# Blended queue ranks, paired out projections, pre-added squares and a new sample update in a two-layer decoder step

## The diff under test

`arrange` no longer ranks operations by the place at which they were recorded but by that place times 130 ns minus the longest way from the operation to the end of the program. The out projections of two heads are accumulated in one bank of PSUM before the residual add, so that heads 0 and 1 are projected beside head 2, and heads 2 and 3 at the end of the layer. In five of the norms, and for two blocks of the final norm, GpSimd adds the squares of the eight tiles up before a single matmul with the ones. For a sample unit, one matmul with a selecting matrix spreads the value row over the partitions, VectorE multiplies and adds with the key as its scalar in two parts, and ScalarE applies the decay in a pass of its own; the masked keys go away. Two small operations of the group norm move from VectorE to GpSimd.

```diff
-        idx = {o: i for i, o in enumerate(self.order)}
         users = {o: [] for o in self.order}
         left = {}
         at = {}
             at[o] = 0.0
             for d in o.deps:
                 users[d].append(o)
+        way = {}
+        for o in reversed(self.order):
+            own = o.cost * DMA_BYTE + 3000.0 if o.is_dma else o.cost + LAG[o.eng]
+            way[o] = own + max([way[u] for u in users[o]], default=0.0)
+        rank = sorted(range(len(self.order)), key=lambda i: i * STEP - way[self.order[i]])
+        idx = {self.order[i]: k for k, i in enumerate(rank)}
...
-        kmask = [SB("kmask%d" % i, [128, 4, 256], BF16) for i in range(2)]
-        kdS = [SB("kdS%d" % i, [128, 256], BF16) for i in range(4)]
+        sel = SB("sel", [128, 16, 128], BF16)
+        ksf = SB("ksf", [128, 4, 2, 16], F32)
...
+                    if h == 2:
+                        wl.append(('out', w_out[0], 4096))
+                        wl.append(('out', w_out[1], 4096))
                     win(h, 2)
-                    if h:
-                        wl.append(('out', w_out[h - 1], 4096))
                     if h < 3:
                         win(h + 1, 0)
                         win(h + 1, 1)
+                wl.append(('out', w_out[2], 4096))
                 wl.append(('out', w_out[3], 4096))
...
+        accA = (aff[:].rearrange("p a b -> p (a b)"), ['aff'])
+        accB = (SB("accb", [128, BW], F32), ['accb'])
+        def square_sum(T, c, c0, n, acc):
+            a, ak = acc[0][:, 0:n], acc[1]
+            if c == 0:
+                aact(a, T.f(c, c0, n), ACT.Square, T.fk(c, c0, n), ak)
+                return None
+            o, ok = square(T, c, c0, n, 'act', sqR.next())
+            if c < 7:
+                tt('pool', a, a, o, ALU.add, ak + ok, ak)
+                return None
+            return a, o, ak + ok
+        def last_sum(x, out, outk):
+            tt('pool', out, x[0], x[1], ALU.add, x[2], outk)
+        def rms_stats(c0, n, tiles=range(8)):
             bank = SX
             pb, pk = bank.take()
-            for c in range(8):
-                mm(pb[:, 0:n], onesb[:], xn[:, c, c0:c0 + n], c == 0, c == 7, ['onesb'] + xk(c, c0, n), [pk])
+            for c in tiles:
+                mm(pb[:, 0:n], onesb[:], xn[:, c, c0:c0 + n], c == tiles[0], c == tiles[-1], ['onesb'] + xk(c, c0, n), [pk])
...
                 def sq_mm(lo):
                     def go():
-                        if lo == 0:
-                            box['ps'] = SX.take()
-                        pb, pk = box['ps']
-                        for c in range(lo, lo + 4):
-                            o, ok = box[c]
-                            mm(pb[:, 0:n], onesb[:], o, c == 0, c == 7, ['onesb'] + ok, [pk])
-                        if lo == 4:
-                            box['r'] = rms_root(pb, pk, n)
-                            SX.free()
+                        pb, pk = SX.take()
+                        o, ok = sqR.next()
+                        last_sum(box['x'], o[:, 0:n], [ok])
+                        mm(pb[:, 0:n], onesb[:], o[:, 0:n], True, True, ['onesb', ok], [pk])
+                        box['r'] = rms_root(pb, pk, n)
+                        SX.free()
                     return go
                 def sq(lo):
                     def go():
                         for c in range(lo, lo + 4):
-                            box[c] = square(B, c, c0, n, 'act', sqR.next())
+                            box['x'] = square_sum(B, c, c0, n, accB)
                     return go
-                steps.extend([sq(0), sq_mm(0), sq(4), sq_mm(4)])
+                steps.extend([sq(0), sq(4), sq_mm(4)])
...
-        def norm_after(T, wcol, tag):
+        def norm_after(T, wcol, tag, acc=None):
             def after(m, b, c0, n):
+                if acc is not None:
+                    x = square_sum(T, m, c0, n, acc)
+                    if m == 7:
+                        last_sum(x, xn[:, 0, c0:c0 + n], xk(0, c0, n))
+                        norm_soon(T, wcol, b, c0, n, tag, [0])
+                    return
...
-            dve(lambda h: h.tensor_scalar(out=s[0:n, 8:9], in0=s[0:n, 7:8], scalar1=EPS, scalar2=None, op0=ALU.add), [sk], [sk], 150)
+            P.op('pool', lambda h: h.tensor_scalar(out=s[0:n, 8:9], in0=s[0:n, 7:8], scalar1=EPS, scalar2=None, op0=ALU.add),
+                 reads=[sk], writes=[sk], cost=230)
             tt('pool', s[0:n, 8:9], s[0:n, 8:9], mhalf[0:n, 0:1], ALU.pow, [sk, 'mhalf'], [sk])
+            P.op('pool', lambda h: h.tensor_scalar(out=s[0:n, 9:10], in0=s[0:n, 6:7], scalar1=s[0:n, 8:9], scalar2=-1.0,
+                                                   op0=ALU.mult, op1=ALU.mult), reads=[sk], writes=[sk], cost=260)
             return s, sk
         def gn_on(po, pok, n, s, sk):
-            stt(s[0:n, 9:10], s[0:n, 6:7], -1.0, s[0:n, 8:9], ALU.mult, ALU.mult, [sk], [sk])
...
-            def out_step(h, wv, wk, m, b, c0, n):
+            def out_step(h, wo, m, b, c0, n):
                 def go():
                     for t in range(8):
                         t0 = off + 128 * t
                         if t0 < c0 + n and c0 < t0 + 128:
-                            assert gated.get((h, t)), (h, t, b)
+                            assert gated.get((h, t)) and gated.get((h + 1, t)), (h, t, b)
                     bank = mainR.next()[0]
                     pb, pk = bank.take()
-                    for e4 in range(4):
-                        gap, gk = g_ap(h, e4, c0, n)
-                        mm(pb[:, 0:n], wv[:, e4, m * 128:(m + 1) * 128], gap, e4 == 0, e4 == 3, wk + gk, [pk])
+                    for i in range(2):
+                        wv = wo[i][0].rearrange("p (k n) -> p k n", k=4)
+                        for e4 in range(4):
+                            gap, gk = g_ap(h + i, e4, c0, n)
+                            mm(pb[:, 0:n], wv[:, e4, m * 128:(m + 1) * 128], gap, i == 0 and e4 == 0, i == 1 and e4 == 3,
+                               wo[i][1] + gk, [pk])
                     hadd(T, m, c0, n, pb, pk)
                     bank.free()
-                    if h == 3:
+                    if h == 2:
                         after(m, b, c0, n)
-                S.main(4 * n, go)
+                S.main(8 * n, go)
...
+                    R, c_, _ = qt(h, 2)
+                    k2 = R.bf(c_).rearrange("p (k n) -> p k n", k=2)[:, :, 0:16]
+                    aact(ksf[:, h, :, :], k2, ACT.Copy, R.bk(c_, 0, 0, 16) + R.bk(c_, 1, 0, 16), [('ksf', h)], scale=1.0 / gam[h])
...
+            def out_block(h, wo, b):
+                for (bb, c0, n) in obl:
+                    if bb == b:
+                        for m in range(8):
+                            out_step(h, wo, m, b, c0, n)
+            def main_g(h):
+                wo = [wget('out'), wget('out')] if h == 2 else None
                 wg = wget('in')
                 wgv = wg[0].rearrange("p (k n) -> p k n", k=8)
-                gs = [(m, b, c0, n) for (b, c0, n) in qbl for m in range(4)]
-                outs = []
-                if with_out:
-                    wo = wget('out')
-                    wov = wo[0].rearrange("p (k n) -> p k n", k=4)
-                    outs = [(m, b, c0, n) for (b, c0, n) in obl for m in range(8)]
-                if h == 3:
-                    for x in gs:
-                        g_step(h, wgv, wg[1], *x)
-                    wrel(wg[2])
-                    for x in outs:
-                        out_step(h - 1, wov, wo[1], *x)
-                else:
-                    k = 0
-                    for i, x in enumerate(gs):
-                        g_step(h, wgv, wg[1], *x)
-                        for y in outs[2 * i:2 * i + 2]:
-                            out_step(h - 1, wov, wo[1], *y)
-                    wrel(wg[2])
-                if with_out:
-                    wrel(wo[2])
+                for (b, c0, n) in qbl:
+                    if wo:
+                        out_block(0, wo, b)
+                    for m in range(4):
+                        g_step(h, wgv, wg[1], m, b, c0, n)
+                if wo:
+                    wrel(wo[0][2])
+                    wrel(wo[1][2])
+                wrel(wg[2])
             main_qkv(0)
...
-                span = gcost + (ocost if h else 0) + (vcost if h < 3 else 0)
-                strm = S.add(chunk_steps(h), 0.97 * span)
-                main_g(h, h > 0)
+                span = gcost + (2 * ocost if h == 2 else 0) + (vcost if h < 3 else 0)
+                strm = S.add(chunk_steps(h), 0.97 * span if h < 3 else 2.2 * span)
+                main_g(h)
                 if h < 3:
                     main_qkv(h + 1)
                 S.finish(strm)
-            wo = wget('out')
-            wov = wo[0].rearrange("p (k n) -> p k n", k=4)
-            for (b, c0, n) in obl:
-                for m in range(8):
-                    out_step(3, wov, wo[1], m, b, c0, n)
-            wrel(wo[2])
```

(87 more changed lines are left out.)

1 line of the change is left out of this document (removed).

## What the kernel has to compute

```python
def swiglu(x, w_gate, w_up, w_down):
    return (jax.nn.silu(x @ w_gate) * (x @ w_up)) @ w_down

def ret_chunk(q, k, v, s0, log_g):
    # S_t = gamma * S_{t-1} + k_t^T v_t ;  o_t = q_t S_t
    ...
    scores = jnp.einsum('bihd,bjhd->bhij', q, k) * dmask
    o = jnp.einsum('bhij,bjhe->bihe', scores, v)
    o = o + jnp.einsum('bihd,bhde->bihe', q, s0.astype(q.dtype)) * cross[None, :, :, None]
    s_new = (jnp.exp(c * log_g)[None, :, None, None].astype(s0.dtype) * s0
             + jnp.einsum('bjhd,bjhe->bhde', k * kdec[None, :, :, None], v).astype(s0.dtype))

def retention_mix(xn, pos, s0, log_g, w_in, gn_w, gn_b, w_out, chunked):
    proj = xn @ w_in
    q, k, v, g = jnp.split(proj, [D_MODEL, 2 * D_MODEL, 4 * D_MODEL], axis=-1)
    ...   # rotary on q and k; chunks of 128 rows for the prompt, one step for the sample
    on = ((of - mu) * lax.rsqrt(var + EPS)).reshape(b, t, RET_HEADS * RET_VDIM)
    on = (on * gn_w + gn_b)
    return (jax.nn.silu(g) * on) @ w_out, s

def trunk(h, pos, pool_prev, ret_prev, chunked):
    for i in range(DEPTH):
        xn = rmsnorm(h, norm_mix[i])
        ...   # layer 0: pooling mixer, layer 1: retention_mix
        h = h + mix
        h = h + swiglu(rmsnorm(h, norm_ffn[i]), w_ffn_gate[i], w_ffn_up[i], w_ffn_down[i])
    return rmsnorm(h, norm_final), jnp.stack(new_pool), jnp.stack(new_ret)
```

## The kernel as it stood

| of the profiled execution | before |
|---|---|
| its own time, us | 1733.19 |
| span of the slowest core (of all: 1726.8 to 1731.6), us | 1731.6 |
| TensorE matmul busy, us (share) | 1657.4 (96%) |
| VectorE busy, us (share) | 990.0 (57%) |
| ScalarE busy, us (share) | 581.9 (34%) |
| GpSimd busy, us (share) | 401.7 (23%) |
| granted TensorE clock, mean of the slowest core | 0.988 |

### Profiler output for the unedited kernel

One profiled execution on the slowest core, in us unless ns is written; L12 is line 12 of the kernel. 1 busy time (PEld: TensorE's weight loads), 2 busy tenths in 40 slices (PEclk: granted clock), 3 DMA queues, 4 the chain that ended last, 5 costly groups with the idle time before them and its releaser, 6 DMA issues.

```text
span 1731.6 us, 32565 instructions; the slowest of 8 cores (1726.8 to 1731.6 us)
## 1 busy us (share of the span) xinstructions
PE 1657.4 (96%) x11128; PEld 1061.3 (61%) x11128; DVE 990.0 (57%) x1868; ACT 581.9 (34%) x1060; POOL 401.7 (23%) x578
## 2 busy tenths in 40 slices
PE   6899999999999979999999999999999997999996
PEld 5566666555565546666666666665565654566665
DVE  4732222857766888788383464356776778422226
ACT  3521012244443453422343432342533444220122
POOL 3000000146657511011000000003656562000000
PEclk9999999999999989999999999999999999999998
DMA  8515434242334377678967998854234441343422
GB/s 182 120 26 97 83 70 80 50 74 58 66 62 81 68 198 196 184 177 188 234 170 175 247 235 215 229 159 72 52 81 94 71 86 37 62 86 64 81 41 99
DMA packets 55744, 201.32 MB, mean 116 GB/s; under 512 B 6688, under 2 KB 21024, under 8 KB 45840
## 3 DMA queue, kind: packets, MB, share of 16 engines
q0 software_dynamic: 15840, 103.82, 35.9%
q1 hardware_dynamic: 39600, 95.07, 16.1%
q10 hardware_dynamic: 144, 0.35, 0.1%
HBM read 256.69 MB, written 47.25 MB: 176 GB/s over the span
## 4 chain that ended last, share of the span: by engine, by line
PE 91%; DVE 5%; issue 2%; ACT 1%; POOL 1%; DMA 0%; DVEq 0%; ACTq 0%; POOLq 0%
PE pb L585 80%; PE po L585 4%; PE psU L585 3%; PE sx L585 3%; DVE xn L597 1%; PE sx L589 1%; DVE rstd L678 1%; DVE hB L597 1%; DVE hA L594 1%; DVE hB L594 0%; DVE stt L1034 0%; DVE stt L597 0%; DVE aff L594 0%; DMA cf_sb<-cf 0%; POOL hC L594 0%
## 5 line engine op out<-in xcount | busy, mean ns | idle before, releaser
L585 PE MATMUL pb<-xn,wring 128*128 128x352 bf16 (+3 forms) x5856 | 897.4, 309 | 8.3 <-DVE hB L594 4.9
L585 PEld LDWEIGHTS pb<-xn,wring 128*128 128x128 bf16 x5856 | 568.5, 98 | 301.0 <-issue 9.3
L585 PE MATMUL pb<-hC,wring 128*128 128x352 bf16 (+4 forms) x2576 | 392.2, 306 | 16.1 <-DVE hB L594 10.6
L594 DVE TENSOR_TENSOR hC<-pb,sg 128x352 bf16<-128x352 f32 (+3 forms) x270 | 136.9, 508 | 379.3 <-PE pb L585 361.5
L585 PEld LDWEIGHTS pb<-hC,wring 128*128 128x128 bf16 x2576 | 246.3, 98 | 141.0 <-issue 22.5
L605 ACT ACTIVATE sg<-pb 128x352 bf16<-128x352 f32 (+3 forms) x270 | 121.5, 452 | 521.8 <-PE pb L585 502.5
L597 DVE SCALAR_TENSOR_TENSOR U<-U,psU 128x1024 f32<-128x1024 f32 x128 | 155.4, 1214 | 33.3 <-PE psU L585 16.0
L594 DVE TENSOR_TENSOR hB<-pb,hB 128x352 f32<-128x352 f32 (+4 forms) x200 | 96.3, 498 | 91.4 <-PE pb L585 87.8
L120 POOL DMA_DIRECT2D wring<-w_gu x44 | 24.4, 555 | 484.2 <-PE pb L585 423.7
L594 DVE TENSOR_TENSOR hA<-pb,hA 128x352 f32<-128x352 f32 (+1 forms) x192 | 95.4, 511 | 70.1 <-PE pb L585 68.6
L585 PE MATMUL pb<-wring,xn 128*128 128x512 bf16 (+1 forms) x544 | 128.8, 379 | 0.0
(11 more groups left out here) (136 smaller groups left out, 1533.5 us busy)
## 6 DMA issues: line engine op xcount, KB each, us to landing
wring<-w_gu POOLq DMA_DIRECT2D x44, 1024.0 KB, 11.2
U<-sret SPq DMA_DIRECT2D x64, 512.0 KB, 7.8
nrs<-U SPq DMA_DIRECT2D x64, 512.0 KB, 7.3
wring<-w_in POOLq DMA_DIRECT2D x24, 1024.0 KB, 10.7
wring<-w_d POOLq DMA_DIRECT2D x16, 768.0 KB, 10.2
wring<-w_d POOLq DMA_DIRECT2D x16, 640.0 KB, 10.7
wring<-w_out POOLq DMA_DIRECT2D x8, 1024.0 KB, 12.5
hA<-xT SPq DMA_DIRECT2D x2, 1408.0 KB, 13.0
```

Source lines behind the costliest of these rows:

```text
L585: return P.op('pe', lambda h: h.matmul(out, lhsT=lhsT, rhs=rhs, start=start, stop=stop), reads=reads, writes=writes, cost=passes * max(_fr ...
L594: return P.op(eng, lambda h: h.tensor_tensor(out=out, in0=a, in1=b, op=op), reads=reads, writes=writes, cost=cost)
```

## Timing with the edit

Faster: a run takes 1.5% less time than it did.

The changed kernel takes 1708.59 us, the median of four executions, against 1734.89 us for the kernel before: a ratio of 0.9849, 95% interval 0.9836 to 0.9862, or 26 us less. The profiled execution took 1707.71 us and its slowest core's span is 1706.2 us.

What follows compares the result with a forecast made beforehand. TensorE was taken to bound the kernel, its matmuls covering 96% of the span. From 1735 us, 35 us of removed matmuls and 12 us of waits came off and 3 us were added: about 1690 us, range 1668 to 1715.

Steps and rivals of the forecast that it cites:

- 35 us of removed matmuls: TensorE's matmuls in norm sums and sample units: 119 and 64 fewer, taken together as 35 us saved because neighbours overlap.
- 12 us of waits won at the ends of the retention layers: TensorE's waits for VectorE's residual adds, 20.9 and 13.7 us: merged out projections win a third, 12 us.
- 3 us for longer norm chains: Where a norm ends a layer, GpSimd's last add lengthens the chain: 3 us added in all.
- The sum did not price it: The new order of the queues: given no figure, it only widened the range.
- their 19 to 26 us: Norm sums, seventeen blocks: one matmul with the ones for eight, 119 fewer at 0.16 to 0.22 us, saves 19 to 26 us.
- up to 19: Sample updates: each of 64 units needs one 512-column matmul for two, at 0.30 us, saving up to 19 us.
- The fear that head 3's chunk recurrence would stand bare: Both retention layers: filler lost; with GpSimd's adds delaying loads and norms over 35 us, about 1745 us; slower's chance 0.08.

## Review

### Why the prediction was right in its direction and too large by 19 us

The prediction said 1690 us, from 35 us of removed matmuls and 12 us of waits won at the ends of the retention layers, less 3 us for longer norm chains, and 1668 to 1715 us as its range. The time was 1708.6 us: faster, inside the range, but with 26 us won and not 45, and mostly for a reason that the sum left out. That it lies inside the range is in part luck: without that reason, the new rank, the same change took 1737.1 us.

**The main cause is the new rank of the operations.** The sum did not price it. With nothing but the rank the old kernel took 1715.3 us, 18.4 us less; with the rank alone undone the changed kernel took 1737.1 us, as slow as the old one. In the traces, TensorE idled 28.3 us at the ends of the two retention layers and at times ran at half its clock there, because VectorE did all eight multiplies of a norm in one block while residual adds, and four full banks, waited. Four stops of 3.45 to 4.94 us came of it, 17.5 us together. The rank puts adds between the multiplies and the next part's matmuls between the last ones of the out projection. That left 11.1 us of idle time there and no stop over 2.30 us; undoing the rank in the changed kernel brought such a block back, with a stop of 7.86 us. With the rank the clock did not fall there any more. Of this the Trainium skill says, in "TensorE: Matmul & The Clock Gate", section "What's actually happening", that an idle TensorE drops to 1.2 GHz and a busy one returns to 2.4 GHz; the trace agrees, with 0.50 granted after the stops before and 1.00 with the rank alone.

**The step that failed is "I take 35 us for both" for the removed matmuls**, 119 of the norms' sums and 64 of the sample updates. TensorE's busy time did fall, by 29.2 us. But its idle time did not: 74.2 us before, 58.6 us with the rank alone, 78.0 us with the whole change. A saving of busy time saved time here only as far as TensorE did not wait for something else instead. With the eight matmuls of each sum put back, the kernel took 1708.9 us, so their 19 to 26 us were worth nothing; 14.9 us less of busy time met 13.6 us more of idle time. With the old sample update put back it took 1716.1 us, so that term was about 7.5 us and not up to 19.

**A part of what stood in their place is late loads of the sample states.** The sample stream moves 64 states of 512 KB in and out under the SwiGLU matmuls. Between 1080 and 1090 us on core 5, the slowest, the matmul of a sample unit stood at the head of TensorE's queue for 5.86 us, because VectorE had not yet updated a state whose load, issued at 1058.5 us, let VectorE begin only at 1083.7 us; the median load lands 5.9 us after its issue. Core 4, which runs the same queues and waited 0.5 us in all for such loads, ended 19.6 us earlier: between 900 and 1100 us its TensorE did not idle, and core 5's idled 9.7 us. When the loads were cut to 64 of 1024 columns, the kernel took 1690.9 us and TensorE idled 64.2 us; that this is the forecast is chance, since the cut is no part of the change. The same cut was worth 8.9 us with the old work and the new rank. That fits loads that were hidden behind matmuls now gone, but it is not shown: the cut also changes the plan of the queues, and the old kernel with its old order was not run with it.

**The 12 us for pairing the out projections came out near, in part by chance.** They were to be waits at the layer ends; with each head's out projection by itself again the kernel took 1720.0 us, 11.4 us more. But the layer ends idled for 13.3 us in that run, against 8.4 us, so only about 5 us of it are idle time there. The granted clock there was 0.98 in that run and 1.00 in the whole change, which is some more of it; the rest lies elsewhere. The fear that head 3's chunk recurrence would stand bare did not come true: the two layer ends idle for 6.5 and 1.9 us.

**GpSimd's adds were thought nearly free, 3 us.** With the sums' matmuls put back the kernel was as fast with full loads, and with cut loads 5.5 us slower, which goes with one state load that was still late there. So GpSimd's adds, or the plan that came with them, cost about what the matmuls had cost. One such cost shows: a norm's multiply on VectorE took 838 ns where GpSimd worked at the same time and 576 ns elsewhere, some 10 us in all; whether it lay on the path is not shown. Even with cut loads TensorE idles 64.2 us in the whole change and 53.0 us with the rank alone, and the 11 us are spread over the start, 300 to 500, 600 to 900 and 1100 to 1200 us with 3 to 5 us each, less 5 us won at the second layer's end. These runs don't show a single cause for them. Nor do they show why the kernel without ScalarE's 64 passes over the states was 16 us slower, at 1724.4 us. The kernel plans its queues by durations that it assumes, and every edit makes another plan; that plan's luck is part of each of these numbers.

### What to carry to other kernels

When queues are static and in order, price the order as a change of its own: here it was worth more than 183 matmuls, and without it they won nothing. Before a busy engine's work is cut, look for transfers that are just in time behind that work, since they can become the next limit, and count what an add on an idle engine does to the engines beside it. And take the time of the slowest core apart from the others': four of the eight cores ended at 1684.0 to 1690.4 us, while the time was 1708.6 us.

### What the runs showed that was not expected

In each of the four executions of the changed kernel, one core of every neighbouring pair (0 and 1, 2 and 3, 4 and 5, 6 and 7) ended 8 to 20 us after the other, and which one changed from execution to execution: 1706.0 and 1688.6 us on cores 0 and 1 in the profiled one, 1692.9 and 1710.0 us in the next. In the profiled execution of the kernel before, the eight spans lay within 4.8 us, and in the changed kernel with the state loads cut to 64 of 1024 columns within 8.1 to 10.9 us. The Trainium skill says in "HBM Reference", section "Specifications (TRN2)", that the two cores of a pair share the bandwidth of their memory. That fits the pairs, and a lost race for it would explain them, but no run here varied one core of a pair alone, so this was argued and not shown.
